# Attention pipeline: ScalarE's copy of the turned probabilities two units behind its exponential instead of one, value products and outputs one unit later

### Which function is being tuned?

```python
s = jnp.einsum('bqhd,bkhd->bhqk', q, k) * scale
p = jax.nn.softmax(jnp.where(mask, s, NEG_INF), axis=-1)
out = jnp.einsum('bhqk,bkhd->bqhd', p, v)
```

### What was edited?

ScalarE's copy moves from one unit behind the exponential to two. TensorE's transposes stay three units behind the scores, the value product goes from four to five, VectorE's output from five to six. The ring of probabilities grows from four buffers to six (the two new ones outside `h_t`), that of turned probabilities from two to three. The PSUM banks, two for the transposes and two for the products, stay as they are, and so do their waits, `pt_ready` at j-1 before the transposes of unit j and `out_done` at j-1 before the product of unit j.

```diff
         s_sb, p_sb = ([room[:, 4 * x + y, :] for y in range(4)] for x in range(2))
+        p_sb += [zone("probs", [P, S])[:, :] for _ in range(2)]
...
-        pt_sb = [zone("probs_t", [P, NT, P]) for _ in range(2)]
+        pt_sb = [zone("probs_t", [P, NT, P]) for _ in range(3)]
...
-                for i in range(N + 4):
+                for i in range(N + 5):
...
                             last = nc.tensor.transpose(banks[2 + j % 2][0:m, k * P:(k + 1) * P],
-                                                       p_sb[j % 4][:, k * P:k * P + m], ident[:, :])
+                                                       p_sb[j % 6][:, k * P:k * P + m], ident[:, :])
                         last.then_inc(turned, 1)
-                    if i >= 4:
-                        j, u = i - 4, units[i - 4]
+                    if i >= 5:
+                        j, u = i - 5, units[i - 5]
                         pe.wait_ge(pt_ready, j + 1)
                         if j >= 2:
                             pe.wait_ge(out_done, j - 1)
...
-                            last = nc.tensor.matmul(banks[4 + j % 2][:, 0:u["v"][0].shape[1]], pt_sb[j % 2][0:m, k, :],
+                            last = nc.tensor.matmul(banks[4 + j % 2][:, 0:u["v"][0].shape[1]], pt_sb[j % 3][0:m, k, :],
...
-                for i in range(N + 1):
+                for i in range(N + 2):
...
-                        if i >= 4:
-                            act.wait_ge(turned, i - 3)
-                        f(nc.scalar.activation(p_sb[i % 4][:, 0:u["nk"]], s_sb[i % 4][:, 0:u["nk"]], ACT.Exp,
+                        if i >= 6:
+                            act.wait_ge(turned, i - 5)
+                        f(nc.scalar.activation(p_sb[i % 6][:, 0:u["nk"]], s_sb[i % 4][:, 0:u["nk"]], ACT.Exp,
                                                bias=st[:, i % 8, 0:1], accum_out=st[:, i % 8, 1:2]), exped, wait=False)
-                    if i >= 1:
-                        j, u = i - 1, units[i - 1]
+                    if i >= 2:
+                        j, u = i - 2, units[i - 2]
                         act.wait_ge(turned, j + 1)
-                        if j >= 2:
-                            act.wait_ge(pv_done, j - 1)
+                        if j >= 3:
+                            act.wait_ge(pv_done, j - 2)
...
-                for i in range(N + 5):
+                for i in range(N + 6):
...
-                    if i >= 5:
-                        j, u = i - 5, units[i - 5]
+                    if i >= 6:
+                        j, u = i - 6, units[i - 6]
```

More of the change, by code:

```diff
@@ L1051, in _ @@
                         act.wait_ge(maxed, i + 1)
-                        if i >= 4:
-                            act.wait_ge(turned, i - 3)
-                        f(nc.scalar.activation(p_sb[i % 4][:, 0:u["nk"]], s_sb[i % 4][:, 0:u["nk"]], ACT.Exp,
+                        if i >= 6:
+                            act.wait_ge(turned, i - 5)
+                        f(nc.scalar.activation(p_sb[i % 6][:, 0:u["nk"]], s_sb[i % 4][:, 0:u["nk"]], ACT.Exp,
                                                bias=st[:, i % 8, 0:1], accum_out=st[:, i % 8, 1:2]), exped, wait=False)
-                    if i >= 1:
-                        j, u = i - 1, units[i - 1]
+                    if i >= 2:
+                        j, u = i - 2, units[i - 2]
                         act.wait_ge(turned, j + 1)
-                        if j >= 2:
-                            act.wait_ge(pv_done, j - 1)
+                        if j >= 3:
+                            act.wait_ge(pv_done, j - 2)
                         m = min(P, u["nk"])
                         w = len(tiles(u)) * P
-                        f(nc.scalar.activation(pt_sb[j % 2][0:m, :, :].rearrange("p a b -> p (a b)")[:, 0:w],
+                        f(nc.scalar.activation(pt_sb[j % 3][0:m, :, :].rearrange("p a b -> p (a b)")[:, 0:w],
                                                banks[2 + j % 2][0:m, 0:w], ACT.Copy), pt_ready, wait=False)
```

### Where does the old version spend its time?

One profiled execution on the slowest core, in us unless ns is written; L12 is line 12 of the kernel. 1 busy time (PEld: TensorE's weight loads), 2 busy tenths in 40 slices (PEclk: granted clock), 3 DMA queues, 4 the chain that ended last, 5 costly groups with the idle time before them and its releaser, 6 DMA issues. The chain is left out here.

```text
span 2444.5 us, 37915 instructions
## 1 busy us (share of the span) xinstructions
PE 2355.5 (96%) x11759; PEld 1923.0 (79%) x11759; DVE 1914.9 (78%) x4354; ACT 1164.6 (48%) x2035; POOL 154.2 (6%) x172
## 2 busy tenths in 40 slices
PE   7999999999999999999999999999899999999997
PEld 5776466778787888888888877788788888888886
DVE  5677788857997788888888867699877777777776
ACT  5674247242286544444444446316744444444443
POOL 1000000000351000000000000015400000000000
PEclk9999999999999999999999999999999999999999
DMA  7524640653213677777677751311155555555553
GB/s 257 190 102 137 236 170 5 236 197 132 78 36 122 231 252 257 253 253 260 252 253 255 257 187 70 127 63 53 62 193 191 192 193 190 190 189 189 189 189 138
DMA packets 144614, 429.31 MB, mean 176 GB/s; under 512 B 15230, under 2 KB 21374, under 8 KB 144510
## 3 DMA queue, kind: packets, MB, share of 16 engines
q1 hardware_dynamic: 144510, 428.08, 50.0%
HBM read 426.99 MB, written 1.05 MB: 175 GB/s over the span
## 5 line engine op out<-in xcount | busy, mean ns | idle before, releaser
L3405 PE MATMUL bank<-v_parts,weighted_high 128*128 128x512 f32 x1952 | 528.7, 392 | 0.5 <-DVE weighted_low L3548 0.5
L3391 PE MATMUL bank<-h_t_parts,u_t_high 128*128 128x512 f32 x1824 | 450.6, 389 | 0.0
L3405 PEld LDWEIGHTS bank<-v_parts,weighted_high 128*128 128x128 f32 x1952 | 351.1, 189 | 65.6 <-issue 2.6
L3391 PEld LDWEIGHTS bank<-h_t_parts,u_t_high 128*128 128x128 f32 x1824 | 342.3, 188 | 71.3 <-DVE u_t_low L3523 0.3
L3469 ACT ACTIVATE u_t_high<-u_ring 128x1024 fp32r<-128x1024 f32 x228 | 242.0, 1061 | 179.6 <-DMA u_ring<-in_peer_u 178.0
L3488 ACT ACTIVATE activated<-activated 128x256 f32<-128x256 f32 x228 | 95.6, 419 | 474.1 <-DVE activated L3536 474.1
L3523 DVE TENSOR_TENSOR u_t_low<-u_ring,u_t_high 128x1024 fp32r<-128x1024 f32 x228 | 278.7, 1222 | 29.4 <-ACT u_t_high L3469 26.6
L3405 PE MATMUL bank<-v_parts,weighted_low 128*128 128x512 f32 x976 | 301.5, 390 | 0.0
L3530 DVE TENSOR_TENSOR v_parts<-v_ring,v_parts 128x1024 fp32r<-128x1024 f32 x242 | 294.4, 1216 | 3.3 <-ACT v_parts L3476 3.3
L3476 ACT ACTIVATE v_parts<-v_ring 128x1024 fp32r<-128x1024 f32 x242 | 255.1, 1054 | 52.5 <-PE bank L3405 51.7
L3394 PEld LDWEIGHTS bank<-h_t_parts,u_t_low 128*128 128x128 f32 x1824 | 248.8, 190 | 17.8
(11 more groups left out here) (600 smaller groups left out, 3579.8 us busy)
## 6 DMA issues: line engine op xcount, KB each, us to landing
v_ring<-in_peer_v SPq DMA_DIRECT2D x244, 512.0 KB, 3.4
u_ring<-in_peer_u SPq DMA_DIRECT2D x228, 512.0 KB, 4.6
panel<-in_l_w_in SPq DMA_DIRECT2D x15, 2048.0 KB, 8.2
late_tiles<-in_ada_w SPq DMA_DIRECT2D x54, 512.0 KB, 4.3
mod_ring<-in_ada_w SPq DMA_DIRECT2D x42, 512.0 KB, 4.6
panel<-in_peer_w_q SPq DMA_DIRECT2D x8, 2048.0 KB, 7.8
panel<-in_l_w_out SPq DMA_DIRECT2D x4, 2560.0 KB, 10.2
early_u<-in_peer_u SPq DMA_DIRECT2D x20, 512.0 KB, 3.3
```

Of the source, the lines that this page charges most:

```text
L3391: nc.tensor.matmul(banks[2 + k][:, :], UTH[:, k, j, :], H2[:, j, :, :].rearrange("p a s -> p (a s)"), start=(j == 0), stop=False, skip_gro ...
L3405: last = nc.tensor.matmul(banks[4 + 2 * t + half][:, :], w[:, t * P:(t + 1) * P], v[k][:, half * 512:(half + 1) * 512], start=opens and n ...
```

### What were the times without the change?

| what | value |
|---|---|
| time, median of 3 runs | 2448.44 us (2446.98 to 2449.4) |
| time of the profiled execution | 2445.76 us |
| its span | 2444.5 us |
| mean granted TensorE clock | 0.992 of full speed |
| busy TensorE / its weight loads / VectorE / ScalarE | 96% / 79% / 78% / 48% |
| share of the chain that ended last, line 3405 / 3391 / 3394 (experts' products) | 14% / 8% / 4% |

### Did it help?

The kernel needs nearly the same time, 0.14% more.

The changed kernel takes 2450.89 us (median of 20 runs, 2448.17 to 2453.03) against 2446.97 us for the kernel before, timed beside it (20 runs, 2444.48 to 2449.88). The ratio is 1.0014, with a 95% interval of 1.0007 to 1.002: 1.7 to 4.9 us slower, 3.9 us by the medians. The profiled execution took 2449.32 us, its span is 2448.1 us.

A forecast was written before the change was run, and what follows sets the result against it. TensorE's stream, in step with VectorE, was taken to bound the three attentions. From 2448.4 us, minus 1 for ended waits, plus 1.1 for drains and a few tenths for stalls, it forecast about 2448.9 us, range 2446.0 to 2452.8.

The forecast's parts named there:

- 1 given back: Second attention: ScalarE's ten waits for transposes, 4.0 us, go; most hides behind VectorE, so the kernel gains 1 us.
- 1.1 for the three drains: End of each attention: the last transposes wait behind one more copy of 0.38 us, about 1.1 us in all.
- a few tenths for stalls: Units of 128 keys: stalls there add a few tenths of a microsecond to the sum.
- the amount of work of neither changes: Three attentions: TensorE's scores, transposes and value products, in step with VectorE, bound them, and both keep their amount of work.
- the half microsecond between copy and product: Third attention before the change: copy at 1508.21, value product at 1509.14, read as half a microsecond the copy could spare.
- The step on the transposes' banks: Third attention's loop: the later copy ends at 1509.76, the transpose reusing its bank comes at 1510.01; fits by 0.25 us.
- The prediction's way to a slower kernel: First two attentions: 80 shorter units each wait 0.08 us more for the bank, 6.4 us, 2455 us; slower by over 0.2%: 0.09.

### Why was the prediction right in its number and wrong in its main term?

The forecast was 2448.9 us, no change, within 2446.0 to 2452.8. The kernel took 2450.89 us against 2446.97 for the kernel before beside it: slower by 3.9 us by the medians, a ratio of 1.0014 (1.0007 to 1.002). The time lies in the range, but the sum behind it had no place for the largest part. It forecast a growth of 0.5 us (1 given back, 1.1 for the three drains, a few tenths for stalls), where 3.9 were measured. And it was luck that the total came within 2.0 us: the sum started from 2448.4 us, a median of three runs, which lies 1.5 us above that of the 20 runs, and this hid nearly half of the miss.

- **The main cause.** The value products moved from four to five units behind the scores, and in the first attention, most of whose units alternate between 128 and 256 keys, that put each long product in front of a long score. With the products moved alone and the copy left where it was, four units took 4.41 us, as in the full change, against 3.96 before. The kernel as a whole was 2.5 us slower than before. With the products moved one unit further, so that long and short meet again, it was 3.96. The kernel as a whole was 5.0 us slower all the same, with still longer drains (5.37 us); the three attentions account for 2.7 us of that, and untouched stretches for the rest. In the full change the first attention went from 43.2 to 46.3 us, and its loop gave 2.3 of the 3.6 us between the two profiled executions. The prediction took the units as equal and never asked which product stands before which score; its words were that "the amount of work of neither changes", which is true and not enough.
- **What makes the pairing matter.** A product waits for VectorE's output of two units back, because there are two product banks. In the trace its weights load 0.11 us after that output ends, before the change at every product and after it at every long one. With a third product bank, taken from the four of the scores, and the rest of the change kept, four units took 3.84 us and the kernel 3.1 us less than before (ratio 0.9978 to 0.9996). The prediction read the half microsecond between copy and product in the third attention as the copy's spare time, and did not ask what else held the product: there too it was the output, which ended at 1509.00, 0.11 us before the product's weights load:

```profile
1508.73 0.27 DVE L1122 TENSOR_SCALAR q_rows<-bank,softmax_stats 128x64 f32<-128x64 f32 x1
...
1509.11 0.52 PEld L1039 LDWEIGHTS bank<-v_rows,probs_t 128*128 128x128 f32 x4
```

- **The step on the transposes' banks was right.** It said that the copy two units behind still fits, by 0.25 us. In the third attention after, a copy ends at 1512.36 and the transposes that reuse its bank load at 1512.59, 0.23 us later, with no wait shown; the steady step stayed at 1.10 and 1.20 us in turn:

```profile
1512.00 0.36 ACT L1064 ACTIVATE probs_t<-bank 128x256 f32<-128x256 f32 x1
...
1512.59 0.36 PEld L1030 LDWEIGHTS bank<-ident,probs 128*128 128x128 f32 x2
```

  The prediction's way to a slower kernel was a wait of each of the 80 units of the first two attentions for that bank, 0.08 us each, 6.4 us in all. It did not come: the first attention got 3.1 us longer by another way, and the second 0.9 us shorter. Such waits do appear once the product banks no longer hold TensorE: with three of them the transposes of the first attention stood for copies seven times between 150 and 180 us, 1.7 us in all.
- **The ends cost about what was forecast, where nothing else changed.** 0.38 us per attention was forecast for one more copy ahead of the last transposes, and nothing for the later product, whose loss the shorter work ahead of it was to give back. The third attention got 0.44 us longer (38.80 to 39.24 us). Its drain grew by 0.76 us, as did that of the first, and the timeline gives two halves. Before:

```profile
1526.07 0.19 ACT L1054 ACTIVATION_READ_ACCUMULATOR h_t<-h_t,softmax_stats 128x1 f32 x1
...
1526.32 0.20 PEld L1029 LDWEIGHTS bank<-ident,h_t 128*128 128x128 f32 x2
...
1528.00 0.28 DVE L1122 TENSOR_SCALAR q_rows<-bank,softmax_stats 128x64 f32<-128x64 f32 x1 [0.35 <-PE bank L1039]
```

  After:

```profile
1528.79 0.19 ACT L1055 ACTIVATION_READ_ACCUMULATOR h_t<-h_t,softmax_stats 128x1 f32 x1
...
1529.36 0.20 PEld L1030 LDWEIGHTS bank<-ident,h_t 128*128 128x128 f32 x2
...
1531.47 0.28 DVE L1123 TENSOR_SCALAR q_rows<-bank,softmax_stats 128x64 f32<-128x64 f32 x1 [0.44 <-PE bank L1040]
```

  From the last exponential's end to the last transposes it was 0.06 us and is 0.38: the copy, as forecast. From those transposes to the end of the last output it was 1.96 us and is 2.39: one product more stands in line. With the products moved alone the drain was 4.59 us against 4.16, which is this second half, and the third attention took 38.70 us, no more than before, since its loop was 0.5 us shorter. So the later product did give back what it cost. The late copy on top of it cost 0.54 us, 0.33 in the drain and 0.2 in the loop, a little more than its own 0.38.
- **The gain of 1 us for copies that no longer wait fell.** The waits went and the time did not. In the second attention ScalarE waited 4.0 us for transposes before, 1.7 with the products late and the copy early, and in no row of the waits view with both late; but it waited for VectorE's maxima instead, 17.9 us against 12.2. The attention took 49.87 us with the early copy and 49.84 us with the late one. It did get 0.9 us shorter than before. From its fifteenth masking to its last it took 26.7 us before and 26.1 after, with the late copy or without, at a granted clock of 1.00 in all three; so 0.6 us of shorter loop go with the later products. The stretch ahead of that got 0.7 us shorter, and there the profile of before shows a clock of 0.71 in its window 358 to 362 us, where the one after shows 1.00; how much of the 0.7 is that clock is open. The drain took 0.4 us back.

Worked out from the profiled pair, the first attention gave +3.1 us (about 2.3 in its loop, 0.8 in its drain), the third +0.4, the second -0.9, and untouched stretches +0.9 that scatter as much between runs of other kernels.

The Trainium skill, Perfetto Trace Analysis, section "Optimization Strategy", says that a gap repeating on the engine that should be saturated can mean that there is too little SBUF or PSUM for the next tile. The trace agrees: TensorE's 0.28 and 0.35 us ahead of every second product went with one more product bank.

The Trainium skill, Perfetto Trace Analysis, section "Matmuls", has independent products rotate through different PSUM banks so that the evacuation of one (its reading out of PSUM) overlaps the next. Here the rotation over two banks was there and too short: with three, the product's wait for VectorE's output is gone from the waits view.

### What carries over to other kernels?

Moving a step by one iteration in a pipeline with units of different sizes changes which sizes meet in one iteration. Write the sizes of two neighbouring iterations out for the old and the new lag, and look for long beside long, above all where a ring of two couples the engines.

Before making a pipeline deeper, find the ring that ends the waits at the place where it is deepened. Here the probabilities and their turned copies got more buffers, and no row of the waits views names either as what held an engine in the first attention's loop; the product banks did. A late step also asks the steps behind it to move: the late copy alone, with the products left four units behind the scores, made the kernel 27.5 us slower. And each move adds to the drain, in the first and third attention 0.4 us for the product and 0.3 us for the copy. Read the whole length beside the drain, since a part can come back in the loop.

Waits of an engine that does not set the pace are no time to be won. ScalarE's waits for the transposes of the second attention went, and it waited for VectorE instead.

### What did the runs show of the hardware that was not expected?

The profile named "issue" as releaser of weight loads that started 0.11 us after the end of VectorE's output, again and again; that the distance was constant gave the releaser where the name did not. With a third product bank the "issue" row of these loads, 6.3 us between 150 and 180 us, was gone.

The clock of TensorE at the start of the first attention differed between profiles though the kernels don't differ ahead of it. In 148 to 152 us the granted clock was 1.00 before and after, and 0.57 to 0.62 in the four experiments, most of the time at the lower of the two levels (1.2 instead of 2.4 GHz). In all six profiles TensorE had stood for 2.11 us just before. From the start of the first score to its masking it then took 0.8 us in three of the four, 0.58 in that with the products six behind, and 0.5 at the full clock. With the products late alone the whole attention was 0.25 us longer than in the full change though its drain was 0.33 us shorter and its steady period the same, so the slow start cost some 0.6 us there, by this estimate. So the lengths of the first attention in the experiments hold a few tenths that aren't theirs, and the four-unit period is the better measure.
